# Four buffers for the row units, an earlier place for weight units in the load queue, and branch B's product before branch A's

## The diff under test

Row units get four buffers: two in X as before and two in parts of the mixer's scratch that are no longer in use at this point. Each engine then has two buffers in turn. The load queue's order interleaves them anew with the weight units. On TensorE, branch B's product goes ahead of branch A's in both halves, and gate B's features ahead of gate A's in the second. ScalarE makes u's high part ahead of unit 17's, VectorE makes u's rest ahead of the norm, and the two branch results are added in the other order. VectorE's list is put in a new order.

```diff
-    for kind in ("A", "B"):
+    for kind in ("B", "A"):
...
-    for kind, by in (("ga", "act"), ("gb", "act"), ("A", "dve"), ("B", "dve")):
+    for kind, by in (("gb", "act"), ("ga", "act"), ("B", "dve"), ("A", "dve")):
...
-    ROWU = [grid(XS[:, k * UNIT:(k + 1) * UNIT], KD) for k in range(2)]
+    ROWU = [grid(a, KD) for a in (XS[:, 0:UNIT], XS[:, UNIT:2 * UNIT], part(17408, UNIT), part(23552, UNIT))]
...
-    for name in ("q", "f0", "v", "u", "cv", "f1", "g", "ga0", "gb0", "A0", "B0", "ga1", "gb1", "A1", "B1", "y"):
+    for name in ("q", "f0", "v", "u", "cv", "f1", "g", "ga0", "gb0", "B0", "A0", "gb1", "ga1", "B1", "A1", "y"):
...
             def row_unit_in(r):
-                if r >= 2:
-                    sp.wait_ge(s["row_pool" if r % 2 else "row_dve"], r // 2)
-                sp.dma_start(XS[:, r % 2 * UNIT:(r % 2 + 1) * UNIT], stream[unit0["row"] + r]).then_inc(s_rowu[r % 2], 16)
+                if r == 2:
+                    sp.wait_ge(s["a_ready"], NT)
+                elif r == 3:
+                    sp.wait_ge(s["o_done"], 8)
+                elif r >= 4:
+                    sp.wait_ge(s["row_pool" if r % 2 else "row_dve"], r // 2 - 1)
+                sp.dma_start(ROWU[r % 4].rearrange("p a b -> p (a b)"), stream[unit0["row"] + r]).then_inc(
+                    s_rowu[r % 4], 16)
...
             row_unit_in(0)
             row_unit_in(1)
+            row_unit_in(3)
             unit_in(20)
             row_unit_in(2)
-            row_unit_in(3)
+            row_unit_in(5)
             unit_in(21)
+            row_unit_in(7)
             row_unit_in(4)
-            row_unit_in(5)
             unit_in(22)
-            for r in range(6, 9):
-                row_unit_in(r)
+            row_unit_in(9)
+            row_unit_in(6)
             unit_in(23)
-            for r in range(9, 13):
-                row_unit_in(r)
+            row_unit_in(11)
+            row_unit_in(8)
+            row_unit_in(13)
             unit_in(24)
-            for r in range(13, 16):
-                row_unit_in(r)
+            row_unit_in(10)
+            row_unit_in(15)
+            row_unit_in(12)
+            row_unit_in(14)
             unit_in(25)
...
-            w_high(17)
-            act.wait_ge(s["o_sq"], 1)
-            nc.scalar.activation(SS2[:, :], SS[:, :], ACT.Sqrt).then_inc(s["o_root"], 1)
...
             act.wait_ge(s["bm_ready"], 4)
+            act.wait_ge(s["kend_ready"], 12)
+            act.wait_ge(s["k_ready"], 5 * 8)
             for g in range(4):
                 nc.scalar.activation(UTH[:, g, :], UT[:, g, :], ACT.Copy).then_inc(s["u_high"], 1)
+            w_high(17)
+            act.wait_ge(s["o_sq"], 1)
+            nc.scalar.activation(SS2[:, :], SS[:, :], ACT.Sqrt).then_inc(s["o_root"], 1)
...
             w_rest(17)
+            for g in range(4):
+                dve.wait_ge(s["u_high"], g + 1)
+                v.tensor_tensor(UTL[:, g, :], UT[:, g, :], UTH[:, g, :], ALU.subtract).then_inc(s["u_rest"], 1)
             dve.wait_ge(s["o_root"], 1)
...
+            w_rest(18)
             row_unit(0)
+            w_rest(19)
+            a_rests()
+            row_unit(2)
+            branch_b(0)
+            w_rest(20)
+            row_unit(4)
             branch_a(0)
-            w_rest(20)
-            branch_b(0)
             w_rest(21)
-            row_unit(2)
             y_rests(0)
-            row_unit(4)
-            w_rest(22)
             row_unit(6)
             row_unit(8)
+            w_rest(22)
+            row_unit(10)
             w_rest(23)
-            row_unit(10)
             row_unit(12)
             w_rest(24)
             row_unit(14)
             w_rest(25)
+            branch_b(1)
+            w_rest(26)
             branch_a(1)
-            w_rest(26)
-            branch_b(1)
             y_rests(1)
...
+            branch("B", 0, (UTH, UTL))
             branch("A", 0, (aTH, aTL))
-            branch("B", 0, (UTH, UTL))
+            for q in range(4, 8):
+                fill(("gb", q))
             for q in range(4, 8):
                 fill(("ga", q))
-            for q in range(4, 8):
-                fill(("gb", q))
+            branch("B", 1, (UTH, UTL))
             branch("A", 1, (aTH, aTL))
-            branch("B", 1, (UTH, UTL))
```

More of the change, by code:

```diff
@@ L315, in mixer @@
     s_raw = [sem(f"raw_unit_arrived{k}") for k in range(RAW)]
-    s_rowu = [sem(f"row_unit_arrived{k}") for k in range(2)]
+    s_rowu = [sem(f"row_unit_arrived{k}") for k in range(4)]
     unit0 = {}
@@ L479, in _ @@
             for r in range(1, U_ROW, 2):
-                pool.wait_ge(s_rowu[1], 16 * (r // 2 + 1))
+                pool.wait_ge(s_rowu[r % 4], 16 * (r // 4 + 1))
+                if r == 1:
+                    pool.wait_ge(s["o_done"], 8)
                 if r > 12:
@@ L483, in _ @@
                 total = ROWSUM[:, 256 * r:256 * (r + 1)]
-                op, u, n = nc.gpsimd.tensor_tensor, ROWU[1], 4 * (r // 2)
+                op, u, n = nc.gpsimd.tensor_tensor, ROWU[r % 4], 4 * (r // 2)
                 op(u, u, CSC[:, :, 0:1].to_broadcast([P, KD, 256]), ALU.mult).then_inc(s["row_sum_pool"], 1)
@@ L650, in sigmoids @@
                 for q in range(4):
-                    if j == 1 and kind == "ga":
-                        act.wait_ge(*item_read(("A", q)))
+                    if j == 1 and kind == "gb":
+                        act.wait_ge(*item_read(("B", q)))
                     elif j == 1:
@@ L656, in sigmoids @@
                     nc.scalar.activation(dst[:, q, :], bank_of((kind, 4 * j + q))[:, :], ACT.Sigmoid).then_inc(s_act, 1)
-                    if q % 2 and (kind, j, q) != ("gb", 0, 3):
+                    if q % 2:
                         w_high(turn_of[f"{kind}{j}", q // 2] + 2)
@@ L671, in _ @@
                 nc.scalar.activation(aTH[:, h, :], bank_of(("aT", h))[:, :], ACT.Copy).then_inc(s["a_high"], 1)
-            w_high(19)
+            w_high(turn_of["B0", 0] + 2)
             w_high(turn_of["A0", 0] + 2)
-            w_high(turn_of["B0", 0] + 2)
             y_highs(0)
+            sigmoids("gb", 1)
             sigmoids("ga", 1)
-            sigmoids("gb", 1)
+            w_high(turn_of["B1", 0] + 2)
+            act.wait_ge(s["row_pool"], 8)
+            y_highs(1)
             w_high(turn_of["A1", 0] + 2)
-            y_highs(1)
-            w_high(turn_of["B1", 0] + 2)
             item_full(act, ("row", 7))
@@ L790, in row_unit @@
             def row_unit(r):
-                dve.wait_ge(s_rowu[0], 16 * (r // 2 + 1))
+                dve.wait_ge(s_rowu[r % 4], 16 * (r // 4 + 1))
+                u = ROWU[r % 4]
                 total = ROWSUM[:, 256 * r:256 * (r + 1)]
-                link(v.tensor_scalar(total, ROWU[0][:, 0, :], CSC[:, 0, 0:1], None, ALU.mult))
+                link(v.tensor_scalar(total, u[:, 0, :], CSC[:, 0, 0:1], None, ALU.mult))
                 for k in range(1, KD):
-                    ins = v.scalar_tensor_tensor(out=total, in0=ROWU[0][:, k, :], scalar=CSC[:, k, 0:1], in1=total,
+                    ins = v.scalar_tensor_tensor(out=total, in0=u[:, k, :], scalar=CSC[:, k, 0:1], in1=total,
                                                  op0=ALU.mult, op1=ALU.add)
@@ L961, in _, with a_rests, branch_b @@
                 mark(v.tensor_tensor(O[:, t, :], O[:, t, :], G[:, t, :], ALU.mult), "a_ready", t + 1)
[L962 to L969, removed]
+            def a_rests():
+                for h in range(4):
+                    dve.wait_ge(s["a_high"], h + 1)
+                    v.tensor_tensor(aTL[:, h, :], bank_of(("aT", h))[:, :], aTH[:, h, :], ALU.subtract).then_inc(s_dve, 1)
+            def branch_b(j):
+                for q in range(4 * j, 4 * j + 4):
+                    dve.wait_ge(*item_read(("gb", q)))
+                    item_full(dve, ("B", q))
+                    v.tensor_tensor(yT[:, q, :], SGB[:, q % 4, :], bank_of(("B", q))[:, :], ALU.mult).then_inc(s_dve, 1)
             def branch_a(j):
@@ L974, in branch_a @@
                     item_full(dve, ("A", q))
[L975 to L981, removed]
+                    v.tensor_tensor(SGA[:, q % 4, :], SGA[:, q % 4, :], bank_of(("A", q))[:, :], ALU.mult).then_inc(
                         s_dve, 1)
-                    dve.wait_ge(*item_read(("B", q)))
-                    mark(v.tensor_tensor(yT[:, q, :], yT[:, q, :], SGB[:, q % 4, :], ALU.add), "summed", q + 1)
+                    dve.wait_ge(*item_read(("A", q)))
+                    mark(v.tensor_tensor(yT[:, q, :], yT[:, q, :], SGA[:, q % 4, :], ALU.add), "summed", q + 1)
             def y_rests(j):
```

## The program it belongs to

```python
# mod = silu(c) @ w_ada + b_ada, 6 x 1024 values; the first two are used at the mixer's start,
# the other four (gt1, sh2, sc2, gt2) at its end: these are the "row" sums (16 units of 256 columns)
sh1, sc1, gt1, sh2, sc2, gt2 = split(silu(c) @ w_ada + b_ada, 6)
a = rms_norm(gated recurrence output) * silu(g)          # 512 x 512, heads of 128
u = gelu(u) * (w_spatial @ layer_norm(gelu(cv)) + b_s)   # 512 x 512
y = sigmoid(h @ W_ga) * (a @ w_branch_a) + sigmoid(h @ W_gb) * (u @ w_branch_b)
x = x + gt1 * rms_norm(y @ w_out)
```

## The kernel as it stood

| what | value |
|---|---|
| time, median of 3 runs | 2347.83 us |
| the profiled execution's own time | 2346.76 us |
| its span in the profile | 2345.0 us |
| mean granted TensorE clock | 0.956 |
| TensorE / VectorE / ScalarE / GpSimd busy | 90% / 52% / 41% / 13% |
| mixer's tail, 380 to 540 us: TensorE busy in each 40 us | 35.28, 30.80, 21.77, 31.83 us |
| granted clock in the same four stretches | 0.91, 0.87, 0.82, 0.84 |

### Its profile

How to read it: one execution, slowest core, us unless ns; L and a number is a source line. 1 busy time by engine, 2 the same in 40 slices (tenths; PEclk the granted TensorE clock), 3 DMA queues, 4 the chain that set the end, 5 groups by cost and what they waited for, 6 DMA issues and landing times. The chain is left out here.

```text
span 2345.0 us, 32481 instructions
## 1 busy us (share of the span) xinstructions
PE 2112.6 (90%) x12034; PEld 1704.1 (73%) x12035; DVE 1227.4 (52%) x2048; ACT 954.6 (41%) x1301; POOL 310.2 (13%) x219
## 2 busy tenths in 40 slices
PE   7999889858789979999997995699899999999998
PEld 4888877647457646777665763688697889899898
DVE  3257587763556634666663663535564343432443
ACT  4346562113136534666553653333333232421422
POOL 0002053440012212222221221000000000000000
PEclk9999989979899989999998998799899999999999
DMA  7211113560659947999995996321112222222321
GB/s 301 72 55 55 54 37 126 187 270 1 244 213 339 335 139 244 337 331 348 333 341 185 342 350 197 116 73 55 37 54 90 90 90 99 90 90 92 105 92 55
DMA packets 62205, 390.65 MB, mean 167 GB/s; under 512 B 16240, under 2 KB 16368, under 8 KB 29680
## 3 DMA queue, kind: packets, MB, share of 16 engines
q1 hardware_dynamic: 42768, 355.22, 40.2%
q0 software_dynamic: 19296, 33.62, 5.9%
HBM read 381.94 MB, written 43.52 MB: 181 GB/s over the span
## 5 line engine op out<-in xcount | busy, mean ns | idle before, releaser
L2225 DVE TENSOR_TENSOR b_w_rest<-ring,b_w_high 128x2048 fp32r<-128x2048 f32 x63 | 144.4, 2292 | 193.9 <-ACT b_w_high L2220 193.7
L1953 PE MATMUL bank<-moe_work 128*128 128x512 f32 x512 | 235.3, 602 | 1.4 <-ACT moe_work L1604 1.4
L1932 PE MATMUL bank<-moe_gu_high,moe_x_high 128*128 128x512 f32 x512 | 209.2, 409 | 16.5 <-DVE moe_x_rest L1774 8.8
L1766 DVE TENSOR_TENSOR moe_gu_rest<-moe_work,moe_gu_high 128x2048 fp32r<-128x2048 f32 x64 | 143.8, 2289 | 124.9 <-ACT moe_gu_high L1577 124.9
L1766 DVE TENSOR_TENSOR moe_gu_rest<-ring,moe_gu_high 128x2048 fp32r<-128x2048 f32 x64 | 143.8, 2288 | 116.6 <-ACT moe_gu_high L1577 116.6
L1936 PE MATMUL bank<-moe_gu_high,moe_x_rest 128*128 128x512 f32 x512 | 203.6, 398 | 0.0
L1935 PE MATMUL bank<-moe_gu_rest,moe_x_high 128*128 128x512 f32 x512 | 202.5, 396 | 0.0
L2220 ACT ACTIVATE b_w_high<-ring 128x2048 fp32r<-128x2048 f32 x63 | 120.2, 1909 | 172.8 <-PE bank L2913 126.8
L2604 PE MATMUL bank<-b_w_rest,b_h_high 128*128 128x256 f32 x608 | 173.5, 285 | 0.0
L1598 ACT ACTIVATE moe_work<-bank,moe_work 128x512 f32<-128x512 f32 x128 | 81.0, 684 | 211.4 <-PE bank L1953 120.3
L2603 PE MATMUL bank<-b_w_high,b_h_high 128*128 128x256 f32 x544 | 158.5, 291 | 2.2 <-DVE b_h_rest L2385 2.0
(11 more groups left out here) (482 smaller groups left out, 5102.1 us busy)
## 6 DMA issues: line engine op xcount, KB each, us to landing
ring<-in_stream_dram SPq DMA_DIRECT2D x106, 1024.0 KB, 4.9
moe_work<-in_experts_dram SPq DMA_DIRECT2D x32, 2048.0 KB, 17.8
moe_work<-in_experts_dram SPq DMA_DIRECT2D x64, 1024.0 KB, 11.6
ring<-in_experts_dram SPq DMA_DIRECT2D x32, 2048.0 KB, 17.5
X<-in_stream_dram SPq DMA_DIRECT2D x16, 1024.0 KB, 5.0
X<-in_x_dram SPq DMA_DIRECT2D x8, 512.0 KB, 7.9
moe_work<-ffn_sums SPq DMA_DIRECT2D x8, 512.0 KB, 5.3
HT<-in_rows_dram SPq DMA_DIRECT2D x1, 2048.0 KB, 15.3
```

The costliest lines, as they stand in the source:

```text
L1766: v.tensor_tensor(WL[o % 4][h], guslot[o % 4][:, HALF * h:HALF * (h + 1)], WH[o % 2][h], ALU.subtract).then_inc(s["w_rest"], 1)
L1932: first = mm(banks[2][:, :], xh[:, k, :], wh[h][:, c], start=(k == 0), stop=False)
L1953: last = mm(banks[4 + j][:, :], HDT[o % 2][:, k, :], w[:, k, 512 * j:512 * (j + 1)], start=(k == 0), stop=(k == 1))
L2225: nc.vector.tensor_tensor(WL[u % FEED], raw(u), high_at(u), ALU.subtract).then_inc(s["w_rest"], 1)
```

## A guess before measuring

VectorE, hindered by GpSimd, was taken to bound the tail: 378 + 58 + 47 = 483 us, plus a 12 us product, 495 instead of about 519. Of these 24 us, 7 go to queue waits: 17 us less, 2331 us, range 2318 to 2344.

## Measured

The edit hardly moved the run time (-0.25%).

| what | before | changed |
|---|---|---|
| time, median of 20 runs each | 2347.51 us | 2342.99 us |
| ratio, with 95% interval | | 0.9975 [0.9964, 0.9986] |
| the profiled execution's own time / its span | 2346.76 / 2345.0 us | 2341.17 / 2339.4 us |
| mean granted TensorE clock | 0.956 | 0.956 |

The kernel is faster by 0.25%, about 5.9 us (3.3 to 8.4 by the interval). The forecast was 17 us. Two of the changed kernel's 20 executions were slow ones of 4229.1 and 4228.0 us, which no run here explains and which the ratio leaves out; the median of the other 18 is 2342.67 us.

The account below looks back on a forecast made before the run.

Parts of the forecast that it names:

- what the buffers do: Mixer's tail: the second buffer takes 5.0 us of transfer waiting out of each of seven GpSimd rounds, 35 us; weight loads move up.
- VectorE and GpSimd hinder each other: Mixer's tail: seven VectorE multiply-adds take 3.61 us with GpSimd idle, 6.88 to 8.86 us beside it.
- the sum: VectorE's list from 378 us through the last row unit and the split behind it: 378 + 58 + 47 = 483 us.
- 0.3 of its speed: VectorE's estimated pace beside GpSimd in the tail: in GpSimd's 58 us of work it does 17 of its own 64.
- branch A's second half (12 us) ends at 495: End of the tail: this product follows VectorE's 483 us and ends at 495 us, where the last product ended about 519.
- The forecast of 24 us less: Tail's end: the last branch product moves from about 519 to 495 us, before queue waits are taken off.
- The 7 us then taken off for queue waits: Load queue: waits between the two row chains should cost some 7 us of the 24, leaving 17 us less.
- nothing net: Tail's start: branch B fills a 4.7 us gap, but u's residue and GpSimd's second unit delay the transposes about as much.

## Looking back

### Why the forecast of 17 us less was too large

**The main cause.** The change (four row buffers instead of two, with a new load order; branch B before A) shortened the mixer's tail, from the end of the recurrence to the last branch add, by 8.6 us, from 163.0 to 154.4, and the kernel by 0.25% [0.9964, 0.9986], about 5.9 us. It took away 29.4 us of VectorE's idle time (45.3 to 16.0 us), but VectorE's same 128 instructions became 20.8 us longer (117.7 to 138.5 us). By the two engines' timelines VectorE is now at work in nearly all of the 72 us in which GpSimd is, where it was in some 53 of 73. With GpSimd's multiplies and first adds left out they take 90.2 us, the tail 121.7 us, and TensorE waits 3.8 us instead of 31.4. The buffers with their load order are enough for the gain: alone they bring the tail to 154.6 us; the new orders of the engines' work alone bring it to 159.2. Buffers and load order were not tried apart.

**Right: what the buffers do, and that VectorE and GpSimd hinder each other.** The prediction had the second buffer take 35 us of waiting out of GpSimd's rounds; its waits for transfers between units fell by 32.2 us, from 66.2 to 34.0. The prediction took GpSimd as never idle from then on, which these 34.0 us contradict, but it counted only GpSimd's working time as hindered, so the sum did not suffer. It gave VectorE 0.3 of its speed beside GpSimd. Seven multiply-adds of 3.61 us took 13.46, which is 0.27. Over the whole tail an estimate gives 0.33: of VectorE's 138.5 us some 66 lie outside GpSimd's work, and the other 24 of the 90.2 us that it needs without GpSimd's multiplies took 72.

**The step that failed: the end of the sum, "branch A's second half (12 us) ends at 495".** The prediction followed VectorE's list to its end, put there at 483 us, and added one product of 12 us. It never summed TensorE's own chain, and that chain ends the tail. TensorE's last wait, 11.2 us for VectorE's split of unit 22 (the first weight unit of gate A's second half), ended at 459.8 us. From there it worked 48.3 us without a gap to the last add: gate A's features until 483.9 us, then both second halves, B's and A's, of 11.3 us each. The forecast of 24 us less is a tail of 139 us. TensorE's own work in the tail is 123.0 us, which would leave 16 us of waits; it waited 31.4 us, always for VectorE: 14.5 at the tail's start, 5.7 between the first branch products and behind them, and 11.2 for unit 22. That is the miss of 15.4 us (24 forecast, 8.6 measured).

By the prediction's own points: VectorE ended its last row unit at 482.6 us but the split behind it only at 488.9, after 4.0 us of waiting for ScalarE, or at 492.1 if the executions are set level (the changed one reached the tail 3.2 us early), instead of 483. Behind that split 19.2 us passed instead of 12, because branch B's second half still ran before A's. So the agreement of 482.6 with 483 is not the forecast come true. The 7 us then taken off for queue waits were a guess in the right direction, by less than the error.

**Wrong, and not shown to cost anything: "nothing net" at the start.** The prediction had branch B's product fill a gap of 4.7 us and the transposes of the recurrence output come as much later. The transposes started 30.6 us after the recurrence's end instead of 21.5, and the first branch product 39.8 us after it instead of 28.1. Two causes show. GpSimd's second unit runs beside the norm: with the four buffers alone, and branch A first, the first product already started at 34.8 us. And u's rest, ahead of the norm, took 9.76 us beside GpSimd instead of 2.49. Branch B's product filled no gap: it needs a bank that holds the transposed recurrence output, which VectorE frees only with a's rest, now behind a row unit, and TensorE waited 5.6 us for it. But with u's rest moved behind the norm, and a's rest ahead of the row unit, the product started at 33.1 us and the tail was 156.6 us, no shorter: the wait came back at a bank that VectorE had to read.

**Where the wait stands is not its cause.** Splitting unit 22 ahead of two row units removed its wait of 11.2 us, brought one of 13.8 us for unit 23, and made the tail 158.7 us. In all four kernels with four buffers and GpSimd's full work VectorE is busy 137.6 to 140.5 us of the tail, and TensorE's waits turn up at different places of its list. Why this one order is 4.3 us worse than the changed kernel was not settled; in it the split of unit 22 ran against GpSimd's multiply and took 5.70 us instead of 2.29, and the transfers of row units 10 and 15 left later.

**From the tail to the time.** The profiled span fell only 5.6 us although the tail ended 11.8 us earlier on the clock: 3.2 us of the 11.8 stood ahead of the tail, in code that is the same, and behind the mixer the profiled execution was 6.2 us longer, also in the same code. Over five profiles of kernels with the same routing that remainder scatters from 1759.7 to 1765.8 us (before 1759.6), with no relation to the tail: with the buffers alone it was 1759.7. Against tails shorter by 8.6 (the change), 8.4 (buffers and load order alone), 6.4 (u's rest late), 4.3 (unit 22 first) and 3.9 us (orders alone) the kernels became faster by 5.9, 8.7, 9.9, 3.5 and 3.3 us (the 3.5 not clear of noise). So the stage's gain reaches the time, each interval being some 3 us wide to either side; one execution's remainder scatters by 6.2 us, and that the changed kernel's remainder is longer in its median run is not shown.

**With GpSimd nearly idle** in both kernels the change is worth 12.1 us (133.8 to 121.7, the first of them a single execution), still not 24. In the changed one TensorE is busy 117.9 of 121.7 us, so little but its own work is left.

### What to carry to other kernels

When a second buffer removes the wait of one of two engines that hinder each other, subtract what the other loses: read how long its instructions are beside the busy neighbour and alone, and expect the freed idle time to be refilled. Then sum the chain of the engine that ends the stage as well, from the point where it last waits for the helper: it is not reached by adding one product to the helper's total. To measure a stage, use a mark inside the trace, since the code ahead of it and behind it can differ by as much as the change brings.

### What the runs showed of the hardware

- Beside GpSimd's SBUF-to-SBUF instructions VectorE's instructions with two SBUF inputs got in about one for each of GpSimd's: 7 multiply-adds in 13.46 us (3.61 alone), 4 subtractions in 9.76 us (2.49). Short ones lose most by factor, 3.7 and 3.9 here; a split of 2.29 us became 5.70, a factor of 2.5.
- A subtraction with one input in PSUM lost nothing: 2.48 us for four, beside a running GpSimd multiply and with GpSimd idle.
- GpSimd lost little in sum: in the tail it was busy 71.9 to 74.7 us in all kernels with its full work, though VectorE's busy time went from 117.7 to 140.5 us. Single multiplies of it took 3.61 to 5.74 us.
